# A paged-attention decode trunk: queries spread by TensorE, one register load for eight page numbers, small blocks scaled by ScalarE

**Profiler page.** One profiled execution on the slowest core, in us unless ns is written; L12 is line 12 of the kernel. 1 busy time (PEld: TensorE's weight loads), 2 busy tenths in 40 slices (PEclk: granted clock), 3 DMA queues, 4 the chain that ended last, 5 costly groups with the idle time before them and its releaser, 6 DMA issues. The chain is left out here.

```text
span 2813.1 us, 63738 instructions
## 1 busy us (share of the span) xinstructions
PE 2614.5 (93%) x22953; PEld 2449.1 (87%) x22953; DVE 1741.4 (62%) x3217; ACT 1087.7 (39%) x2483; POOL 1243.1 (44%) x1296
## 2 busy tenths in 40 slices
PE   6999999998999999999997797979898999999999
PEld 5898999998999999999886686859688999999998
DVE  4677678665333346896465676766875444458984
ACT  5121211464444445442542232232364444444444
POOL 3000000455555566454743333332476666665544
PEclk8999999999999999999998999999999999999999
DMA  7422111635777655643233433434553343457443
GB/s 257 143 77 94 50 39 46 212 113 156 211 213 210 208 162 170 246 157 96 63 123 86 130 113 116 135 109 148 164 175 96 117 146 116 143 161 252 160 142 111
DMA packets 391852, 398.38 MB, mean 142 GB/s; under 512 B 34243, under 2 KB 353334, under 8 KB 389702
## 3 DMA queue, kind: packets, MB, share of 16 engines
q1 hardware_dynamic: 369650, 363.91, 40.9%
q10 hardware_dynamic: 13780, 23.05, 2.3%
q0 software_dynamic: 8192, 8.40, 1.0%
HBM read 291.46 MB, written 103.48 MB: 140 GB/s over the span
## 5 line engine op out<-in xcount | busy, mean ns | idle before, releaser
L1448 POOL TENSOR_TENSOR op_l<-raw,op_h 128x512 fp32r<-128x512 f32 (+1 forms) x396 | 518.5, 1314 | 423.9 <-ACT op_h L2119 409.5
L4124 PE MATMUL bank<-t_high,op_h 128*128 128x258 f32 x1736 | 498.0, 287 | 17.0 <-ACT tq L2147 9.4
L4125 PE MATMUL bank<-t_low,op_h 128*128 128x258 f32 x1736 | 493.4, 284 | 0.0
L4126 PE MATMUL bank<-t_high,op_l 128*128 128x258 f32 x1736 | 491.1, 283 | 0.0
L4124 PE MATMUL bank<-hh,whi 128*128 128x344 f32 (+3 forms) x1324 | 436.1, 329 | 19.7 <-POOL hl L1343 3.6
L4126 PE MATMUL bank<-hh,wlo 128*128 128x344 f32 (+3 forms) x1324 | 419.1, 317 | 0.0
L4125 PE MATMUL bank<-hl,whi 128*128 128x344 f32 (+3 forms) x1324 | 419.0, 316 | 0.0
L4124 PEld LDWEIGHTS bank<-t_high,op_h 128*128 128x128 f32 x1736 | 329.6, 190 | 30.8 <-issue 25.1
L4125 PEld LDWEIGHTS bank<-t_low,op_h 128*128 128x128 f32 x1736 | 331.3, 191 | 0.0
L4126 PEld LDWEIGHTS bank<-t_high,op_l 128*128 128x128 f32 x1736 | 330.7, 191 | 0.0
L4124 PE MATMUL bank<-td,op_h 128*128 128x258 f32 x1008 | 288.5, 286 | 19.5 <-DVE xT L3594 16.2
(11 more groups left out here) (521 smaller groups left out, 6113.0 us busy)
## 6 DMA issues: line engine op xcount, KB each, us to landing
raw<-in_w_gu SPq DMA_DIRECT2D x84, 512.0 KB, 4.8
pk<-in_cache_ckv SPq DMA_DIRECT2D x256, 128.0 KB, 2.2
ada_x<-in_w_ada SPq DMA_DIRECT2D x28, 1024.0 KB, 8.2
act_high<-st_all SPq DMA_DIRECT2D x86, 258.0 KB, 5.2
act_low<-st_all SPq DMA_DIRECT2D x86, 258.0 KB, 5.4
act_raw<-tq SPq DMA_DIRECT2D x164, 129.0 KB, 4.0
raw<-in_w_down SPq DMA_DIRECT2D x48, 384.0 KB, 4.1
wst<-in_w_in_even SPq DMA_DIRECT2D x28, 512.0 KB
```

What stands on the lines that cost most here:

```text
L1448: nc.gpsimd.tensor_tensor(op_l[p][:, 0:t.half, :], op_source(p, t), op_h[p][:, 0:t.half, :].bitcast(F), ALU.subtract).then_inc(op_lo.sem, 1)
L4124: mm(out, wh_, xh_, start=start, stop=False, skip_group_check=more)
L4125: mm(out, wh_, xl_, start=False, stop=False, skip_group_check=more)
L4126: return mm(out, wl_, xh_, start=False, stop=stop, skip_group_check=more)
```

**Starting point.**

| what | value |
|---|---|
| median of three runs | 2813.94 us |
| profiled execution | 2814.97 us, span 2813.1 us |
| TensorE matmul (PE) busy | 2614.5 us, 93% |
| VectorE (DVE) busy | 1741.4 us, 62% |
| GpSimd (POOL) busy | 1243.1 us, 44% |
| ScalarE (ACT) busy | 1087.7 us, 39% |

**Computes.**

```python
def latent_scores(q_lat, q_rope, ckv, kr):
    s = jnp.einsum('nthc,nsc->nhts', q_lat, ckv) + jnp.einsum('nthr,nsr->nhts', q_rope, kr)
    return s.astype(F32) * MLA_SCALE
...
def mla_prompt_attend(q_lat, q_rope, ckv, kr):
    T = q_lat.shape[1]
    outs = []
    for i in range(T // Q_BLOCK):
        lo, hi = i * Q_BLOCK, (i + 1) * Q_BLOCK
        s = latent_scores(q_lat[:, lo:hi], q_rope[:, lo:hi], ckv[:, :hi], kr[:, :hi])
        mask = jnp.arange(hi)[None, :] <= jnp.arange(lo, hi)[:, None]
        p = jax.nn.softmax(jnp.where(mask, s, NEG), axis=-1).astype(ckv.dtype)
        outs.append(jnp.einsum('nhts,nsc->nthc', p, ckv[:, :hi]))
    return jnp.concatenate(outs, axis=1)

def mla_sample_attend(q_lat, q_rope, ckv_new, kr_new, ckv_past, kr_past):
    ...
    s_past = latent_scores(q_lat, q_rope, ckv_past, kr_past)
    s_new = latent_scores(q_lat, q_rope, ckv_new, kr_new)
    ...
    p = jax.nn.softmax(jnp.concatenate([s_past, s_new], axis=-1), axis=-1).astype(ckv_new.dtype)
    return (jnp.einsum('nhts,nsc->nthc', p[..., :P], ckv_past)
            + jnp.einsum('nhts,nsc->nthc', p[..., P:], ckv_new))
...
ckv_past = cache_ckv[j, page_table].reshape(Bs, past_len, KV_LORA)
kr_past = cache_krope[j, page_table].reshape(Bs, past_len, ROPE_D)
```

**Modification.** Three things are changed. The 24 small DMAs are gone: TensorE multiplies slices of the identity matrix with `qall` into PSUM bank 5 (24 matmuls for each pair, at the start of its attention), VectorE builds the first sample's query blocks straight from PSUM and copies the second sample's queries to `qrep`. SyncE and GpSimd load the eight page numbers of a step with one call. The probabilities of a small block are multiplied by the reciprocal on ScalarE; VectorE still takes the reciprocal.

```diff
--- before.py
+++ after.py
@@ -587,7 +587,7 @@
         keyr = wst[0][:, 4:KT, :]
         accs = wst[1][:, 4:KT, :].rearrange("p (n k) m -> p n (k m)", n=2)
         knew = spare_hi[0][0:NS, 0:CT * P]
-        qrep = spare_hi[0][:, 2 * P:2 * P + QB * 2 * MH].rearrange("p (j n h) -> p j n h", j=QB, n=2)
+        qrep = spare_hi[0][:, 2 * P:2 * P + QB * MH].rearrange("p (j h) -> p j h", j=QB)
         qbd_k = spare_lo[1][:, 2 * P:2 * P + KB * CG * MH].rearrange("p (j i h) -> p j i h", j=KB, i=CG)
         wx = nc.alloc_sbuf_tensor_at("wx", [2, P], F, offset=wx_at)[:]
         qall = spare_hi[1][:, 0:(CT + 2) * NS * MH].rearrange("p (k n h) -> p k n h", k=CT + 2, n=NS)
@@ -805,7 +805,9 @@
         a_saved = [Count(x_loaded[1], 80), Count(xt_bank, 2 * KT + 1)]
         x_kept = [Count(xt_dve, 2 * KT + 1), Count(ssq_ready, TB + 3), Count(st_saved, 16 * HEADS + 16)]
         rows_kept, rows_back = sem("rows_kept"), sem("rows_back")
-        key_ready, qrep_in = Count(kr_ready, NC), Count(wuk_loaded, 16)
+        share_ready = Count(cqs_ready, 1)
+        key_ready = Count(kr_ready, NC)
+        spread_ready, spread_taken = Count(wt_ready, MH), Count(wt_taken, MH)
         quarter_ready, quarter_free = Count(rtok_ready, 3), Count(masks_ready, 2)
         raw_kept = [Count(rows_kept, 32 * len(KEPT_ROWS)), Count(rows_back, 32 * len(KEPT_ROWS))]
         td_dve, td_hi, td_lo = Count(quarter_free.sem, 2 + KT), Count(quarter_ready.sem, 3 + KT), Count(siluc_ready, 1)
@@ -1154,8 +1156,9 @@
 
             def page_step(r, d):
 
-                at = [sp.value_load(ptab[0:1, (r * STEPS + d) * ST + j:(r * STEPS + d) * ST + j + 1], min_val=0,
-                                    max_val=cache_ckv.shape[1] - 1) for j in range(ST)]
+                first = (r * STEPS + d) * ST
+                _, at = nc.values_load_multi_w_load_instructions(ptab[0:1, first:first + ST], [mybir.EngineType.SP], min_val=0,
+                                                                 max_val=cache_ckv.shape[1] - 1)
                 for j, page in enumerate(at):
                     q = 2 * (d % 2) + j // CG
                     if j % CG == 0:
@@ -1180,18 +1183,6 @@
                     dst_r = krope_prompt[0, 0, i * P:(i + 1) * P, :] if i < TB else krope_sample[0, :, 0, :]
                     sp.dma_start(dst_c, ctok[b][0:rows, 0:CT * P]).then_inc(tk_saved[b], 16)
                     sp.dma_start(dst_r, ctok[b][0:rows, CT * P:PW]).then_inc(tk_saved[b], 16)
-
-            def queries_repeated(r):
-
-                if r > 0:
-                    sp.wait_ge(q_ready, 3 * r)
-                for i in range(CG):
-                    rows = slice(i * GB, (i + 1) * GB)
-                    for jj in range(P // GB):
-                        sp.dma_start(qrep[rows, CT * jj:CT * jj + CT], qall[jj * GB:(jj + 1) * GB, 0:CT, 2 * r:2 * r + 2, :]
-                                     ).then_inc(qrep_in.sem, 16)
-                    for jj in range(RB):
-                        sp.dma_start(qrep[rows, KB + jj], qall[jj * GB:(jj + 1) * GB, CT, 2 * r:2 * r + 2, :]).then_inc(qrep_in.sem, 16)
 
             def tokens_saved():
                 for b in range(4):
@@ -1221,7 +1212,6 @@
                 pair_weights(0, 8, 10)
                 sp.wait_ge(ql_ready, MH)
                 sp.wait_ge(knew_ready, 1)
-                queries_repeated(0)
                 tokens_saved()
                 page_step(0, 1)
                 for r in range(PAIRS):
@@ -1236,8 +1226,6 @@
                             x_reloaded(r)
                         if r == PAIRS - 1 or d < STEPS - 1:
                             page_step(r, d + 2)
-                        if r < PAIRS - 1 and d == 4:
-                            queries_repeated(r + 1)
                         if r == PAIRS - 1 and d == 3:
                             sp.wait_ge(w_split, G_FFN1 + 2)
                             load(G_FFN1, 0, plain_raw[0], gate_up(1)[:, :, 0, 0, :])
@@ -1589,9 +1577,10 @@
                     s = r * STEPS + d
                     if s >= 2:
                         pool.wait_ge(*key_ready(ropes_turned(s - 2)))
-                    for j in range(ST):
-                        q, i = 2 * (d % 2) + j // CG, s * ST + j
-                        page = pool.value_load(ptab[0:1, i:i + 1], min_val=0, max_val=cache_krope.shape[1] - 1)
+                    _, at = nc.values_load_multi_w_load_instructions(ptab[0:1, s * ST:(s + 1) * ST], [mybir.EngineType.Pool], min_val=0,
+                                                                     max_val=cache_krope.shape[1] - 1)
+                    for j, page in enumerate(at):
+                        q = 2 * (d % 2) + j // CG
                         pool.dma_start(pr[q][:, j % CG, :], cache_krope[0, bass.ds(page, 1)].rearrange("o p c -> p (o c)")
                                        ).then_inc(rope_in[q], 16)
 
@@ -2575,6 +2564,12 @@
                     nc.scalar.activation(pp[u % 2][:, 0:w], src[:, 0:w], ACT.Exp, bias=amx[u % 2][:, 1:2],
                                          scale=MLA_SCALE, accum_out=amx[u % 2][:, 2:3]).then_inc(p_ready, 1)
 
+                def small_normalised(u):
+                    e, q, small = unit(u)
+                    act.wait_ge(*share_ready(r * TB + u // 2 + 1))
+                    p = pp[u % 2][:, 0:(q + 1) * P]
+                    nc.scalar.mul(p, p, amx[u % 2][:, 3:4]).then_inc(pn_ready, 1)
+
                 def turned(u):
                     e, q, small = unit(u)
                     act.wait_ge(pt_bank[0], u0 + u + 1)
@@ -2605,6 +2600,7 @@
                         page_probs(d - 1)
                     turned(u)
                     late_turned(u)
+                    small_normalised(u + 1)
                     if u > 0:
                         output(u - 1)
                     if u + 2 < 2 * TB:
@@ -3753,12 +3749,16 @@
             def query_blocks(r, n):
 
                 if n == 0:
-                    dve.wait_ge(*qrep_in(16 * CG * (P // GB + RB) * (r + 1)))
+                    dve.wait_ge(*spread_ready(CG * (r + 1)))
+                    spread = bank[5][:, 0:QB * 2 * MH].rearrange("p (j n h) -> p j n h", j=QB, n=2)
                 on = blk[:].unsqueeze(1).unsqueeze(3)
                 for dst, first, end in ((qbd_r[:], KB, QB), (qbd_k, 0, KB)):
-                    ins = v.tensor_tensor(dst, qrep[:, first:end, n, :].unsqueeze(2).to_broadcast([P, end - first, CG, MH]),
+                    src = spread[:, first:end, 0, :] if n == 0 else qrep[:, first:end, :]
+                    ins = v.tensor_tensor(dst, src.unsqueeze(2).to_broadcast([P, end - first, CG, MH]),
                                           on.to_broadcast([P, end - first, CG, MH]), ALU.mult)
                 ins.then_inc(q_ready, 1)
+                if n == 0:
+                    v.tensor_copy(qrep, spread[:, :, 1, :]).then_inc(spread_taken.sem, 1)
 
             def block_masks():
 
@@ -3874,6 +3874,10 @@
                 def maxima(u):
                     unit_maxima(r, u)
 
+                def share_of(u):
+                    dve.wait_ge(p_ready, u0 + u + 1 + 2)
+                    v.reciprocal(amx[u % 2][:, 3:4], amx[u % 2][:, 2:3]).then_inc(share_ready.sem, 1)
+
                 def normalised(u):
                     e, q, small = unit(u)
                     dve.wait_ge(p_ready, u0 + u + 1 + 2)
@@ -3898,7 +3902,7 @@
                     ropes_out(r, d)
                     if d > 0:
                         page_probs_out(r, d - 1)
-                    normalised(u + 1)
+                    share_of(u + 1)
                     if d > 0:
                         low_output(u - 1)
                     if u + 2 < 2 * TB:
@@ -4726,6 +4730,24 @@
 
                 pe.wait_ge(fill_out, r * NF + FILL[key] + 2)
 
+            def queries_spread(r):
+
+                pe.wait_ge(fill_out, r * NF + 1)
+                if r == 0:
+                    pe.wait_ge(knew_ready, 1)
+                for jj in range(P // GB):
+                    for i in range(CG):
+                        at = jj * CT * 2 * MH
+                        out = bank[5][i * GB:(i + 1) * GB, at:at + CT * 2 * MH].rearrange("p (k n h) -> p k n h", k=CT, n=2)
+                        mm(out, ident[:, jj * GB:(jj + 1) * GB], qall[:, 0:CT, 2 * r:2 * r + 2, :], start=True, stop=True)
+                for jj in range(RB):
+                    for i in range(CG):
+                        at = (KB + jj) * 2 * MH
+                        out = bank[5][i * GB:(i + 1) * GB, at:at + 2 * MH].rearrange("p (n h) -> p n h", n=2)
+                        ins = mm(out, ident[:, jj * GB:(jj + 1) * GB], qall[:, CT, 2 * r:2 * r + 2, :], start=True, stop=True)
+                        if jj == RB - 1:
+                            ins.then_inc(spread_ready.sem, 1)
+
             def page_scores(r, d):
 
                 n = d // 4
@@ -4757,6 +4779,8 @@
 
                 pe.wait_ge(dp_ready, r * STEPS + d + 1)
                 fill(r, "probs", d)
+                if d == 0:
```

(2 more changed lines are left out.)

**Predicted.** TensorE was taken to set the end, waiting in attention for VectorE, which waits for SyncE's copies and page loads. Terms 14 + 38 + 8 + 4 - 6 = 58 us gave 2756 us, range 2740 to 2774 us.

**Effect.** The kernel now needs 1.6% less time.

The changed kernel takes 2770.72 us (median of 4 runs, 2768.66 to 2772.05) against 2814.72 us for the kernel before in the same session: a ratio of 0.9841 (95% interval 0.9824 to 0.9858), 44 us faster.

The account below looks back on a forecast made before the run.

Parts of the forecast that it names:

- 52 us of holes: Attention: TensorE's 14.5 us wait opening pair 0 and 40.4 us of output low-half waits vanish, winning 14 and about 38 us.
- 4 us of clock: Granted clock was 0.89 in the stretch with both holes of pair 0; a steadier TensorE may win 4 us.
- 6 us of added work: 24 added matmuls per pair, at most about 1.5 us with weights, plus VectorE's copy, some 0.3 us: 6 us cost.
- the register loads: SyncE's page steps: loads cost about 4.6 us per step; fewer alone give little but let pages stay ahead.
- the scaling of the small blocks: Attention steps: multiplication of up to 0.49 us leaves VectorE, 32 times about 0.4 us, of which 8 us taken as gain.
- strongest way to the other side: Reciprocal's hand-over and shared PSUM bank make TensorE wait 2 us more in 32 steps, 64 us: about 2820 us; slower 0.03.

**Why the time fell by 44 us and not by 58.**

The changed kernel takes 2770.72 us against 2814.72 us, ratio 0.9841 (0.9824 to 0.9858). It was forecast at 2756 us, with a range of 2740 to 2774 us that holds the measured time, in part by luck. In the four attentions the removal of the copies brought 54.8 us, where its terms (52 us of holes and 4 us of clock, less 6 us of added work) give 50; the register loads brought 6.9 us, where no term stood; and the scaling of the small blocks missed its term by 24.5 us. Two errors went one way and the largest the other.

**The main cause of the gain is the removal of SyncE's 24 query copies.** With the queries spread by TensorE and nothing else, the kernel takes 2752.92 us against 2814.92 us, and the time in the four attentions falls from 461.2 to 406.4 us, by 54.8 us. Each copy holds SyncE's queue for about 0.6 us and a set of 24 for 16 to 17 us; one set stood ahead of pair 0, the others between page loads that VectorE needed. The prediction named both holes and priced them at 14 + 38 = 52 us. With the queries spread by TensorE alone, TensorE's wait for the output's low half falls from 40.4 to 4.8 us and that for the scaled probabilities from 18.9 to 1.8 us, 52.7 us together, so that step was right. The Trainium skill, "DMA: Bandwidth & Descriptors", section "Anatomy of one DMA", counts a fixed cost of about 2 us per DMA, mainly until completion, for DMAs that GpSimd issues. Here SyncE issues, and the issue counts more: ahead of pair 0 the 24 issues took 15.6 us one after another (1501.32 to 1516.92 us), and VectorE went on 1.2 us after the last.

**TensorE's added work was priced too high.** It was put at up to 1.5 us for each pair, and with VectorE's copy at 6 us in all. In the changed kernel the first spread starts at 1505.05 us and ends at 1505.66, in the timeline of TensorE:

```profile
1505.05 0.43 PE L4742 MATMUL bank<-spare,ident 128*32 128x32 f32 x29 [0.58 <-PE bank L4130]
...
1505.33 0.33 PE L4747 MATMUL bank<-spare,ident 128*32 128x16 f32 x15
```

That is 0.6 us, and so it is in each pair; TensorE waited 1.5 us in all ahead of the four, and VectorE's copy takes 0.23 us. Together that is 4.8 us for the four pairs. The records of matmuls of 32 output partitions overlap: 29 of them, each of about 196 ns, lie within 0.43 us. The Trainium skill, "TensorEngine Tiling (Array Packing)", section "Key Properties", says that different tiles of the array can run their matmuls in parallel; the trace agrees with it.

**The register loads had no term, and they matter in one pair.** The prediction held that eight loads cost SyncE 4.6 us per step and that fewer of them let the pages stay ahead. Of the 4.61 us before the page loads only 1.5 us goes with one load in place of eight, since each page number still needs its own register work. With one load for eight and nothing else changed the kernel takes 2805.1 us (ratio 0.997, 0.995 to 0.9989). On top of the spreading they change nothing in pairs 0 to 2 (79.1, 106.7 and 106.7 us with or without) and 6.9 us in pair 3 (113.9 to 107.0), where the pages of the rotary keys, loaded by GpSimd, came late and the granted clock was 0.97 instead of 1.00. The whole-kernel medians with and without them, 2757.55 and 2752.92 us, do not resolve that. The Trainium skill, "DMA: Bandwidth & Descriptors", section "Latency and other measured facts", has a floor of about 600 ns for such a load. In this trace the record of a load for a single number is 267 ns and that of one for eight 530 ns on SyncE, both below that floor; with the register work between them, one single load starts 0.56 us after the other (eight starts from 1592.9 to 1596.8 us before the change), which is near it.

**The step that failed is the term for the small blocks.** It was put at 8 us of gain, since up to 0.49 us per step leaves VectorE, which paces the steps, for ScalarE, which is mostly idle. It is a loss: with the scaling put back on VectorE the kernel takes 2757.55 us instead of 2770.72, and the four attentions 399.5 us instead of 416.0, so the term is 16.5 us the other way, where 8 us of gain was forecast. About 4 us of these go with a lower granted clock in three pairs (0.98 instead of 1.00). VectorE did lose the work (309.6 us busy instead of 320.5), but on ScalarE the scaling was put ahead of the cast of the previous output, and it has to wait for VectorE's reciprocal. The cast is therefore late, and VectorE waits for it in every step: 29.0 us in 32 waits instead of 6.4 us in 4. The prediction named a costly hand-over as its strongest way to the other side, but on the wrong path: it had TensorE wait for the probabilities, and that wait is 1.4 us in all. With the cast put ahead of the scaling, the kernel takes 2749.79 us and the attentions 394.4 us, so against the scaling on VectorE a loss of 16.5 us turns into a gain of 5.1 us. What failed is thus the assumption that work taken from VectorE costs nothing on an engine that is mostly idle: where it stands in that engine's order decides. The Trainium skill, "Trainium Architecture — The Big Picture", section "What this means for kernel authors", says that the engines are independent unless a semaphore is put between them. The trace agrees in that the two engines run side by side until one waits for a semaphore. It shows besides that an engine's own order ties works together that share no data: the cast at 1668.02 us of the changed kernel stood behind a scaling that waited 1.20 us for VectorE, and with the swap the cast started as soon as TensorE's output was there.

**The clock gave a part.** The prediction had 4 us for it. In the hole ahead of pair 0 the granted clock was 0.52, and in the same stretch of the changed kernel, which has no such hole, 1.00 (before, then changed; the second figure behind the stretch is TensorE's busy time):

```profile
1510.00:1520.00 10.00, 0.24 (x1) 0.24 (x2) 1.83 (x8) 0.00 (x0) 0.00 (x0) 0.52 0.06 7
1510.00:1520.00 10.00, 8.07 (x152) 7.23 (x150) 7.40 (x19) 3.77 (x12) 6.64 (x13) 1.00 0.51 150
```

Over the whole of pair 0 it rose from 0.88 to 0.98, in pairs 1 and 2 from 0.94 to 1.00 and 0.98, and in pair 3 it fell from 1.00 to 0.98. TensorE's busy time in the four attentions is 361.0 us before, 359.3 after, and 354.3 with the scaling on VectorE, where the clock is 1.00 in all four. Since the spreading adds about 2 us of work, my estimate is that the full clock is worth about 9 us of TensorE's time, and that the changed kernel has about 4 of them. They are a part of the terms above and not one more.

The sum in the attentions: 54.8 us by the spreading, 6.9 by the register loads, -16.5 by the scaling, which is 45.2 us; the rest of the span, which the change hardly touches, was 2.5 us longer in the profiled execution. The terms depend on this order: ahead of the spreading, with the copies still there, the register loads alone shorten the attentions by 11.3 us and not by 6.9.

**What to carry to other kernels.**

Before a work is moved to an idle engine, look at what stands behind it in that engine's order, and put it behind whatever the busy engine waits for: idle time is no evidence that a place in the order is free. Many small DMAs on the queue that also feeds the main loop cost their issue time one after another; where a few matmuls can move the same data, TensorE pays far less (here 0.6 us in place of 16 to 17 us). When three things are changed at once, time each alone: here one of them paid for nearly all, one mattered in a single pair, and one took about a quarter of what the other two won back.

**What the runs showed that was not expected.**

A single register load in place of eight shortened SyncE's stretch ahead of the page loads only from 4.61 to 3.13 us. The loads themselves fell from 8 times 267 ns to 537 ns, but the register work for each page number, 147 ns each and about 0.3 us from one to the next, stayed as it was.

The part of the span outside the four attentions, which the change barely touches, differs by up to 9.3 us between the profiled executions: 2351.6 us with the spreading alone, 2354.4 in the changed kernel, 2360.9 with the register loads alone (spans of 2758.0, 2770.4 and 2810.8 us less 406.4, 416.0 and 449.9). Just ahead of pair 0 the granted clock of ten-microsecond stretches was as low as 0.50 before and 0.56 after, and pair 0 began at 1500.71 and 1505.94 us. Differences of a few microseconds between whole kernels are better read within a stage.
